# Layer norm sums of a conformer convolution added on GpSimd, with gating and convolution one up unit earlier

**Trace summary.** The page is one execution under the profiler, slowest core; times in us unless marked ns, Lnnn a source line. Parts: engine busy times, 40 slices in busy tenths (PEclk is TensorE's granted clock), DMA queues, the critical chain, the costliest instruction groups (busy, mean ns, idle before and its releaser), DMA issues.

```text
span 1494.2 us, 25380 instructions; the slowest of 8 cores (1484.5 to 1494.2 us)
## 1 busy us (share of the span) xinstructions
PE 1416.9 (95%) x7724; PEld 641.7 (43%) x7864; DVE 842.3 (56%) x1593; ACT 853.9 (57%) x1359; POOL 502.6 (34%) x559
## 2 busy tenths in 40 slices
PE   5789898999999999999999999999999999999996
PEld 2434443444444444444444444444444444444443
DVE  2755565336962378543874459633785438744852
ACT  3455666327774288543885367841885438844852
POOL 0001463203750038400653027510383016531760
PEclk9999999999999999999999999999999999999999
DMA  8998993668969965438544476437554385344632
GB/s 183 225 245 174 219 205 113 141 163 219 254 201 223 230 226 173 161 134 227 169 165 169 139 198 210 157 135 187 202 173 160 134 228 174 125 141 160 207 134 78
DMA packets 59843, 267.40 MB, mean 179 GB/s; under 512 B 6976, under 2 KB 19520, under 8 KB 35392
## 3 DMA queue, kind: packets, MB, share of 16 engines
q1 hardware_dynamic: 54816, 231.17, 49.0%
q0 software_dynamic: 4896, 34.61, 14.1%
HBM read 242.29 MB, written 40.37 MB: 189 GB/s over the span
## 4 chain that ended last, share of the span: by engine, by line
PE 70%; ACT 8%; DMA 8%; issue 6%; DVE 4%; SPq 2%; POOL 1%; ACTq 0%; DVEq 0%; POOLq 0%
PE ps L474 47%; PE ps L602 18%; DMA ring<-w_all 4%; PE ps L542 4%; ACT mx L638 2%; DMA scr<-ring 2%; DVE xb L776 2%; SPq L1035 2%; DMA ring<-scr 1%; ACT L650 1%; POOL g L925 1%; ACT bb L726 1%; DVE vln L812 1%; DVE acc L899 1%; ACT st_r L650 1%
## 5 line engine op out<-in xcount | busy, mean ns | idle before, releaser
L474 PE MATMUL ps<-y,ring 128*128 128x512 bf16 x3507 | 788.1, 381 | 27.2 <-DMA ring<-w_all 5.4
L474 PEld LDWEIGHTS ps<-y,ring 128*128 128x128 bf16 x3584 | 347.7, 98 | 446.5 <-issue 43.3
L950 POOL TENSOR_TENSOR acc<-acc,bb 128x510 f32<-128x510 f32 x176 | 223.9, 1272 | 580.3 <-DVE acc L899 579.5
L602 PE MATMUL ps<-g,ring 128*128 128x512 bf16 x1383 | 310.0, 380 | 5.2 <-DMA ring<-w_all 3.8
L925 POOL TENSOR_TENSOR g<-acc 128x510 bf16<-128x510 f32 x176 | 226.0, 1286 | 7.5 <-ACT acc L616 7.2
L602 PEld LDWEIGHTS ps<-g,ring 128*128 128x128 bf16 x1408 | 138.1, 98 | 171.7 <-issue 7.0
L724 ACT ACTIVATE acc<-ps,vecs_s 128x510 f32<-128x510 f32 x176 | 136.8, 777 | 48.7 <-PE ps L474 33.9
L776 DVE SCALAR_TENSOR_TENSOR y<-xb,vecs_s,st_r 128x512 bf16<-128x512 f32 x128 | 86.2, 747 | 136.5 <-ACT st_r L653 136.5
L638 ACT ACTIVATE mx<-xb 128x512 bf16<-128x512 f32 x184 | 99.1, 618 | 98.3 <-PE ps L474 69.8
L906 DVE SCALAR_TENSOR_TENSOR acc<-ps,vecs_s,acc 128x510 f32<-128x510 f32 x176 | 131.7, 748 | 19.0 <-DVE acc L903 0.9
L729 ACT ACTIVATE acc<-ps,vecs_s 128x510 f32<-128x510 f32 x176 | 137.4, 781 | 7.7 <-PE ps L474 7.6
(11 more groups left out here) (123 smaller groups left out, 1010.3 us busy)
## 6 DMA issues: line engine op xcount, KB each, us to landing
ring<-scr SPq DMA_DIRECT2D x138, 1024.0 KB, 5.6
ring<-w_all POOLq DMA_DIRECT2D x30, 1024.0 KB, 13.6
scr<-ring SPq DMA_DIRECT2D x21, 1024.0 KB, 11.4
ash<-a SPq DMA_DIRECT2D x128, 135.0 KB, 5.8
xb<-xs SPq DMA_DIRECT2D x33, 512.0 KB, 6.9
outT<-xb SPq DMA_DIRECT2D x64, 256.0 KB, 6.3
ring<-scr SPq DMA_DIRECT2D x12, 768.0 KB, 4.2
ring<-w_all POOLq DMA_DIRECT2D x4, 768.0 KB, 14.9
```

Source lines behind the costliest of these rows:

```text
L474: mm = pe.matmul(out, lhsT, rhs, start=(i == 0), stop=(i == len(pairs) - 1))
L602: mm = pe.matmul(psb[b][:, :], rv[:, c, i * 128:(i + 1) * 128], g[:, f0 + c, :], start=f0 + c == 0, stop=f0 + c == NFC - 1)
L950: pool.tensor_tensor(out=ag[:, 2:TT], in0=ag[:, 2:TT], in1=bbuf[jj % 2][:, 2:TT], op=ALU.add).then_inc(p_add, 1)
```

**Old kernel.**

| | before |
|---|---|
| median of the runs | 1499.88 us |
| lowest of the runs | 1495.72 us |
| the profiled execution's own time | 1495.82 us |
| its span, slowest core | 1494.2 us (cores: 1484.5 to 1494.2) |
| TensorE matmul busy | 1416.9 us, 95% |
| ScalarE busy | 853.9 us, 57% |
| VectorE busy | 842.3 us, 56% |
| GpSimd busy | 502.6 us, 34% |
| the chain that ended last | TensorE 70%, ScalarE 8%, DMA 8%, issue 6%, VectorE 4% |

**Task.**

```python
y = rms_norm(h)
z = y @ w_in + b_in                     # value | gate | u | v, 512 each
A = silu(layer_norm(causal_dwconv31(value * sigmoid(gate))))
B = gelu(u) * (tril(W_s) @ layer_norm(gelu(v)) + b_s)   # per block of 128 positions
h = h + concat[A, B] @ w_out
g, v = split(causal_dwconv3(rms_norm(h) @ w_up))        # 2 x 2816
h = h + (silu(g) * v) @ w_down
out = rms_norm(h)
```

**Modification.** For tiles 2 to 8 ScalarE no longer writes the bf16 copy of a conv chunk, and it writes the square in f32 into `csq` (the memory of `y1`). A new stage `lsum` on GpSimd adds chunks 1, 2 and 3 to the running sums of values and of squares, in f32, and writes the last sums as bf16 into two rows of `mx`. `st2` is then two matmuls, one for each sum. `sp` and `conv` move up by one slot; `st2` and `lna` stay in slot 8. Tiles 0 and 1 keep the eight matmuls.

```diff
         if nxt <= NT:
             for ch in range(4):
-                put(3 + ch, ("sp", nxt, ch))
-            put(6, ("conv", nxt, 0))
-            put(7, ("conv", nxt, 1), ("conv", nxt, 2))
-            put(8, ("conv", nxt, 3), ("st2", nxt), ("lna", nxt))
+                put(2 + ch, ("sp", nxt, ch))
+            put(5, ("conv", nxt, 0))
+            put(6, ("conv", nxt, 1), ("lsum", nxt, 1), ("conv", nxt, 2))
+            put(7, ("lsum", nxt, 2), ("conv", nxt, 3), ("lsum", nxt, 3))
+            put(8, ("st2", nxt), ("lna", nxt))
...
+        csq = y1[:].rearrange("p (c a) t -> p c (a t)", c=4).bitcast(F32)
+        csum = vt[:, 0, :]
+        lsums = (mx[:, 0, :], mx[:, 1, :])
...
                     sums = [("mean", ti), ("msq", ti)]
+                    if ti > 1:
+                        pe.wait_ge(p_lsum, 6 * (ti - 1))
+                        for i, label in enumerate(sums):
+                            b, use = plan[label]
+                            if use > 1:
+                                pe.wait_ge(free[b], use - 1)
+                            pe.matmul(psb[b][:, 0:T], ones5[:], lsums[i], start=True, stop=True).then_inc(full[b], 1)
+                        continue
...
                     act.activation(out=cc_of(ti, ch), in_=src, func=AF.Identity, bias=vcol(C_CB + ch), scale=1.0)
-                    act.activation(out=yc_of(ti)[:, ch, :], in_=src, func=AF.Identity, bias=vcol(C_CB + ch), scale=1.0)
-                    act.activation(out=yc_of(ti)[:, 4 + ch, :], in_=src, func=AF.Square, bias=vcol(C_CB + ch),
+                    if ti == 1:
+                        act.activation(out=yc_of(ti)[:, ch, :], in_=src, func=AF.Identity, bias=vcol(C_CB + ch), scale=1.0)
+                    act.activation(out=yc_of(ti)[:, 4 + ch, :] if ti == 1 else csq[:, ch, :], in_=src, func=AF.Square, bias=vcol(C_CB + ch),
                                    scale=1.0).then_inc(rsem(stage), 1)
...
+                elif kind == "lsum":
+                    _, ti, ch = stage
+                    no = 6 * (ti - 2)
+                    if ch == 1:
+                        pool.wait_ge(*free_of(("conv", ti, 0)))
+                    pool.wait_ge(*free_of(("conv", ti, ch)))
+                    sums = ((cu[:, 0, :] if ch == 1 else csum, cu[:, ch, :], csum), (csq[:, 0, :], csq[:, ch, :], csq[:, 0, :]))
+                    for i, (in0, in1, out) in enumerate(sums):
+                        if ch > 1:
+                            pool.wait_ge(p_lsum, no + 2 * (ch - 2) + i + 1)
+                        pool.tensor_tensor(out=lsums[i] if ch == 3 else out, in0=in0, in1=in1, op=ALU.add).then_inc(p_lsum, 1)
```

More of the change, by code:

```diff
@@ L327, in build_nc @@
         d_y = sem("d_y")
+        p_lsum = sem("p_lsum")
         a_gv = sem("a_gv")
@@ L446, in build_nc @@
         cc_of = lambda ti, ch: cc_h[:, ch, :] if ti == 0 else cc1[ch] if ti == 1 else cu[:, ch, :]
-        yc_of = lambda ti: (yc_h, yc1)[ti] if ti < 2 else y1
+        yc_of = lambda ti: (yc_h, yc1)[ti]
         mix_of = lambda ti, k: mx_h[:, k, HALO - 2:HALO] if ti == 0 else mx[:, k, :]
```

**Effect.** Run time went up by 2.4%.

The changed kernel took 1534.71 us (median of four runs, lowest 1533.19), the kernel before 1499.86 us beside it. The ratio is 1.0244 with a 95% interval of 1.0227 to 1.0262: slower by 2.4%, some 37 us.

The account below looks back on a forecast made before the run. TensorE was taken to bound the kernel where the change acts. The terms -9.4 - 5.3 + 3.5 = -11 us, from 1495.7 to 1499.9 us before, gave about 1487 us, range 1477 to 1504 us.

Parts of the forecast that it names:

- -9.4 us of matmuls leave the engine that sets the end: In tiles 2 to 8, dropping six of eight statistics matmuls each, 42 in all, takes 9.4 to 11 us off TensorE.
- So this wait goes: TensorE's wait before its last two statistics matmuls, for conv chunk 3's evictions, goes as conv 3 runs earlier: 5.3 us saved.
- The wait for GpSimd: At the statistics matmuls TensorE waits for the new f32 adds on GpSimd, about 0.5 us per tile, 3.5 us in all.
- The way to the other side that was named: Late f32 adds make TensorE wait for statistics or banks with delayed gating adds: +20 us; slower by over 2% 0.06.

**Why the prediction was wrong.**

The prediction was 1487 us, in a range of 1477 to 1504; the time was 1534.7.

- **The main cause: the gating, moved up by one unit, was not costed at all.** The prediction summed the matmuls, the convolution's wait and the GpSimd adds, and put the earlier gating at nothing, without a reason. TensorE's gating matmuls need `vln`, the normalized v, from VectorE, which writes it behind the output norm of the tile before. In the kernel before, that result had been ready 3.09 us ahead of its use; one up unit (32 matmuls) is 7.07 us. So TensorE waited 4.02 us in the tile shown, about 4 us in each of five tiles, and 27.0 us over the kernel, where before it had waited 7.1 us, once, at the start. With the gating alone put back the kernel took 1504.47 us (ratio to before 1.0041); with the gating alone moved up in the kernel before it took 1529.96 us (1.0235, against 1.0244 for the whole change).
- **Most waits were paid twice.** Behind the 4.02 us of idle time TensorE was granted 0.50 of its clock for 4.8 us, and the next up unit took 9.66 us in place of 7.08. With 16 useless matmuls put into the wait the gating came no earlier, the up unit took 7.08 us and the ratio fell to 1.0162. By the ratios the 2.44% split into 0.8% for the clock (1.0244 - 1.0162, 12 us), 1.2% for the gating's delay itself (1.0162 - 1.0041, 18 us) and 0.4% for all the rest of the change (6 us); by their intervals the first two are good to about 0.3 points. The delay was six waits of about 4 us, 24 us; with the wait filled, TensorE's other waits, for GpSimd and for gate banks, were 4.5 us shorter in all than with the gating put back. The Trainium skill says in "TensorE: Matmul & The Clock Gate", section "HAM oscillation — how this bites in real kernels", that in a kernel which waits for DMA in each pass of its loop the wait takes TensorE back to half clock every time. This case's traces agree for most waits, with 0.50 granted behind the 4.02 us, but not for all: with the gating alone moved up, one wait of 3.73 us was followed by an up unit of 7.07 us at a granted 1.00.
- **The order of VectorE's work alone is not the cure.** With `vln` written ahead of the output norm the wait for it was gone, but TensorE then waited 14.5 us, in six tiles, for the PSUM bank of the gating (the piece of memory that its matmuls write into; in this kernel a bank is used again only after another engine has read it). VectorE read it 12.5 us after it was written, and was busy for 11.1 of the 12.9 us from the start of those matmuls; the kernel took 1524.63 us. That VectorE's other work there is the reason is read from this trace, and was not tested.
- **"-9.4 us of matmuls leave the engine that sets the end" failed.** They left the engine, yet with the gating put back the kernel was 0.4% slower than before, not 0.7% faster. Around the statistics the end is not set by TensorE alone: after them comes the layer norm on VectorE and ScalarE, and until VectorE frees the next gate's bank 13.5 us pass in the kernel before (949.22 to 962.71). TensorE has two up units of work for that time, 13.97 us, before it runs out of banks. With so little slack, time saved ahead of that point came back as a wait for banks: 14.3 us passed with the gating put back (780.52 to 794.79), and TensorE waited 7.3 us in all for gate banks where it had waited 3.3. The same layer norm made the halo's matmuls wait 5.9 us once, early in the kernel, where it had been 2.6.
- **"So this wait goes" (5.3 us of the statistics for the last chunk of the convolution) was right about the wait and wrong about the time.** With the convolution alone moved up the statistics of tiles 2 to 8 no longer waited, but the waits for gate banks rose from 3.3 to 8.3 us, the halo's one wait from 2.6 to 5.2, and the kernel took 1500.00 us (ratio 1.0015).
- **The wait for GpSimd was mis-sized:** 3.5 us were expected; 12.9 us were measured with the gating put back, about 1.8 us per tile. The prediction had TensorE reach the statistics when it had before, behind 1.91 us of matmuls of the last convolution chunk, but the same change moves that chunk ahead. In the tile shown of the kernel with the gating put back TensorE was done with its up unit at 778.17, and the last add ended at 779.67. GpSimd is idle for two thirds of the kernel before, but around the adds of this tile, from 759.18 to 785.48, it waited for another engine only once, for 0.66 us. Here too the wait only hid another: with GpSimd's small sums for the tile borders put off until later it fell to 0.8 us, the waits for gate banks rose from 7.3 to 22.4, and the kernel slowed from 1504.47 to 1509.58 us.
- **The way to the other side that was named** (TensorE waits 5 us in each of seven tiles, 1518 us) had a fair size per tile and the wrong place: it put the wait at the statistics or at the gate adds, and it left the clock out.

That banks ran out because of the layer norm is read from the waits of these kernels; no kernel with a shorter layer norm was run. The 0.4% of the rest is accounted for by waits and not by a run for each: 9.4 us of matmuls less, 7.6 us more of waiting for the statistics' sums, 4.0 us more for gate banks and 3.3 us more for the halo's bank make +5.5 us, an estimate, against 6.6 us measured with the gating put back.

**What to carry to other kernels.**

Before work is moved up in an engine's order, take from the trace how long each of its inputs had been ready when it was used; if the move is longer than that slack, the difference is a wait (here 7.07 - 3.09 = 3.98 us, measured 4.02). Price a wait of TensorE with the half-clock stretch that can stand behind it (here up to 2.7 us behind 4 us), and count a saving as time only after you have followed it to the next wait for a PSUM bank. A share of busy time (GpSimd's 34%) says nothing about the few up units into which the new work is put.

**What the runs showed of the hardware.**

Useless matmuls in a wait that cannot be shortened paid: with 16 of them (3.62 us) in place of idle time the granted clock stayed at 1.00, the following 32 matmuls took 7.08 us instead of 9.66, and the kernel gained 0.8%.

What an idle wait costs behind itself was not steady. With the gating alone moved up, on the slowest core, the 32 matmuls behind five waits of 4.0 us took 8.36 to 9.81 us, and those behind one of 3.73 us took 7.07. With `vln` written first, the 16 matmuls behind six waits of 2.4 us took between 3.61 and 5.30 us.
